# Two transformer blocks in one kernel: four re-orderings, among them the second attention's items in pairs

## What was changed

Four edits of order. The shift's product is made as a row (four column groups in bank 4, copied to SBUF by VectorE), and turned to two columns between the halves of block 11. In the first group of mlp0 the sums stand at j = 0, 1, 4, 5, 6, 7 and the columns at j = 2, 6, 7. `band` is loaded behind pool block 2. In the second attention TensorE's loop steps by two items; ScalarE's and VectorE's loops are unchanged.

```diff
+COLS0 = (2, 6, 7)
...
+        srow = at("srow", [P, BC], F32, A + 75 * KB)
...
                 load(b0 + g, t["w_pool"][g], nk=2)
-                if g == 1:
+                if g == 2:
                     wait_block(sp, FIRST["pool"] - 1)
                     sp.dma_start(band[:], t["band"]).then_inc(band_in, 16)
...
-            def shift_columns(b):
+            def shift_rows(b):
                 pe.wait_ge(raw_full[b % RAW], 16 * (b // RAW + 1))
+                for k in range(KC):
+                    g = k % 4
+                    last = pe.matmul(bank[4][32 * g:32 * g + 32, 0:BC], mod(0, 3, k).to_broadcast([P, 32]), raw[:, b % RAW, k, :], start=(k < 4), stop=(k >= 4))
+                last.then_inc(srow_full, 1)
+
+            def shift_columns():
+                pe.wait_ge(srow_ready, 1)
                 for half in range(2):
-                    for k in range(KC):
-                        last = pe.matmul(bank[4][:, half:half + 1], raw[:, b % RAW, k, P * half:P * half + P], mod(0, 3, k), start=(k == 0), stop=(k == KC - 1))
+                    last = pe.matmul(bank[4][:, BC + half:BC + half + 1], srow[:, P * half:P * half + P], sel[:, 0:1], start=True, stop=True)
                 last.then_inc(ccol_full, 1)
+
+            def behind(b, half):
+                if b == 9 and half == 0:
+                    mod_columns(5)
+                if b == 11 and half == 0:
+                    shift_columns()
 
             for b in range(8, 12):
                 if b == 11:
-                    shift_columns(FIRST["mlp0"])
+                    shift_rows(FIRST["mlp0"])
...
-                        if layer == 0 and j in ((2, 4, 6) if first else (1, 3, 5)):
-                            mod_columns(MOD0 // 2 + (j - 1) // 2, q, 6)
+                        if layer == 0 and j in (COLS0 if first else (1, 3, 5)):
+                            mod_columns(MOD0 // 2 + (COLS0.index(j) if first else j // 2), q, 6)
...
-            for i in range(len(ITEMS2) + 4):
+            for i in range(0, len(ITEMS2) + 4, 2):
                 if i < len(ITEMS2):
                     scores2(i)
+                    scores2(i + 1)
                 if i >= 4:
                     values2(i - 4)
-                if i < len(ITEMS2):
-                    gate_part(i)
-                if 2 <= i <= len(ITEMS2) + 1:
-                    turn2(i - 2)
+                    values2(i - 3)
+                for n in (i, i + 1):
+                    if n < len(ITEMS2):
+                        gate_part(n)
+                    if 2 <= n <= len(ITEMS2) + 1:
+                        turn2(n - 2)
...
                 if b == 11:
+                    dve.wait_ge(srow_full, 1)
+                    dve.tensor_copy(srow[:], bank[4][:, 0:BC]).then_inc(srow_ready, 1)
                     dve.wait_ge(ccol_full, 1)
-                    dve.tensor_copy(ccol[:], bank[4][:, 0:2]).then_inc(ccol_ready, 1)
+                    dve.tensor_copy(ccol[:], bank[4][:, BC:BC + 2]).then_inc(ccol_ready, 1)
...
-                        if layer == 0 and j < 6:
+                        if layer == 0 and (j < 2 or first and j >= 4):
+                            mod_sum(MOD0 + (j if j < 2 else j - 2), q, 6)
+                        elif layer == 0 and not first and j < 6:
                             mod_sum(MOD0 + j, q, 6)
```

More of the change, by code:

```diff
@@ L209, in build_program @@
         ccol_full, ccol_ready = sem("ccol_full"), sem("ccol_ready")
+        srow_full, srow_ready = sem("srow_full"), sem("srow_ready")
         ctx_full, ctx_free = sem("ctx_full"), sem("ctx_free")
@@ L1438, in _ @@
             pe.wait_ge(p_norm, 2 * len(PAIRS))
-            def shift_columns(b):
+            def shift_rows(b):
                 pe.wait_ge(raw_full[b % RAW], 16 * (b // RAW + 1))
+                for k in range(KC):
[4 more added lines that the diff above has]
+                pe.wait_ge(srow_ready, 1)
                 for half in range(2):
-                    for k in range(KC):
-                        last = pe.matmul(bank[4][:, half:half + 1], raw[:, b % RAW, k, P * half:P * half + P], mod(0, 3, k), start=(k == 0), stop=(k == KC - 1))
+                    last = pe.matmul(bank[4][:, BC + half:BC + half + 1], srow[:, P * half:P * half + P], sel[:, 0:1], start=True, stop=True)
                 last.then_inc(ccol_full, 1)
+            def behind(b, half):
[3 more added lines that the diff above has]
+                    shift_columns()
             for b in range(8, 12):
                 if b == 11:
-                    shift_columns(FIRST["mlp0"])
+                    shift_rows(FIRST["mlp0"])
                 product(b, uh, ul, ready=(lambda k: pe.wait_ge(o_lo, max(k - 3, 1))) if b == 8 else None,
-                        after=(lambda half: mod_columns(5) if half == 0 else None) if b == 9 else None)
+                        after=lambda half: behind(b, half))
                 if b % 2:
@@ L1941, in group @@
                             dve.tensor_tensor(al[:, m], v1[:, m % 2], f32(ah[:, m]), ALU.subtract).then_inc(a_lo, 1)
-                        if layer == 0 and j in ((2, 4, 6) if first else (1, 3, 5)):
-                            mod_store(MOD0 // 2 + (j - 1) // 2, q, 6)
+                        if layer == 0 and j in (COLS0 if first else (1, 3, 5)):
+                            mod_store(MOD0 // 2 + (COLS0.index(j) if first else j // 2), q, 6)
                 if layer == 0:
```

## The program it belongs to

```python
# first block, layer 0: mixer (Fourier and neighbourhood attention), then
h = h + g1 * y
h = h + g2 * (maximum(modulate(rms_norm(h, n2), sh2, sc2) @ w1, 0) ** 2) @ w2     # "mlp0"
# layer 1: a pooling mixer ("pool"), then the same kind of MLP ("mlp1")
# sh*, sc*, g* of both layers: silu(c) @ w_mod + b_mod

# second block: sliding window attention with a sink, 16 heads of 64, keys of this and the previous 128 tokens
scores = q @ k.T * scale, masked;  probs = softmax([scores, sink])[..., :-1];  out = probs @ v
...
merged = sigmoid(gate_a) * (y_attn @ w_branch_attn) + sigmoid(gate_b) * (y_hgrn @ w_branch_hgrn)
# w_out, then a gated MLP ("ffn") and a final norm
```

## Baseline

| | us |
|---|---|
| median of 3 runs | 1993.01 (1992.65 to 1993.41) |
| the profiled execution, own time | 1994.16 |
| its span from first to last instruction | 1992.3 |
| TensorE busy in the span | 1952.2 |
| VectorE, ScalarE, GpSimd busy | 978.0, 684.6, 921.6 |
| mean granted TensorE clock | 0.995 |

### Profiler output for the unedited kernel

One profiled execution on the slowest core, in us unless ns is written; L12 is line 12 of the kernel. 1 busy time (PEld: TensorE's weight loads), 2 busy tenths in 40 slices (PEclk: granted clock), 3 DMA queues, 4 the chain that ended last, 5 costly groups with the idle time before them and its releaser, 6 DMA issues. The chain is left out here.

```text
span 1992.3 us, 25763 instructions
## 1 busy us (share of the span) xinstructions
PE 1952.2 (98%) x10116; PEld 1606.3 (81%) x10116; DVE 978.0 (49%) x1471; ACT 684.6 (34%) x904; POOL 921.6 (46%) x699
## 2 busy tenths in 40 slices
PE   8999999999999999999999999999999999999998
PEld 6976788788888778888888767888888888888886
DVE  4667879483846461423334463376663453122123
ACT  4323733122222432222234454365554342212122
POOL 3334365454546434444555223444444565444444
PEclk9999999999999999999999999999999999999999
DMA  8453163444342312222232112212122222222211
GB/s 341 169 171 135 44 232 127 174 176 156 149 165 97 137 64 103 105 85 105 84 105 93 63 43 80 104 66 82 67 84 86 85 91 100 106 86 105 101 68 43
DMA packets 42782, 223.07 MB, mean 112 GB/s; under 512 B 12736, under 2 KB 13248, under 8 KB 17344
## 3 DMA queue, kind: packets, MB, share of 16 engines
q1 hardware_dynamic: 42688, 221.77, 30.7%
HBM read 217.55 MB, written 2.10 MB: 110 GB/s over the span
## 5 line engine op out<-in xcount | busy, mean ns | idle before, releaser
L1001 POOL TENSOR_TENSOR wl<-raw,wh 128x512 fp32r<-128x512 f32 x611 | 840.8, 1407 | 1002.3 <-ACT wh L542 907.0
L1106 PE MATMUL bank<-uh,wh 128*128 128x512 f32 x1432 | 571.0, 399 | 2.3 <-POOL wl L1001 1.1
L1108 PE MATMUL bank<-uh,wl 128*128 128x512 f32 x1432 | 558.6, 390 | 0.0
L1107 PE MATMUL bank<-ul,wh 128*128 128x512 f32 x1432 | 558.5, 390 | 0.0
L542 ACT ACTIVATE wh<-raw 128x2048 fp32r<-128x2048 f32 (+1 forms) x149 | 281.4, 1888 | 575.3 <-PE bank L1108 563.2
L1106 PE MATMUL bank<-ah,wh 128*128 128x512 f32 x848 | 332.3, 392 | 2.5 <-DVE al L1941 2.5
L1108 PE MATMUL bank<-ah,wl 128*128 128x512 f32 x848 | 330.8, 390 | 0.0
L1107 PE MATMUL bank<-al,wh 128*128 128x512 f32 x848 | 330.5, 390 | 0.0
L1106 PEld LDWEIGHTS bank<-uh,wh 128*128 128x128 f32 x1432 | 269.1, 188 | 69.3 <-issue 10.3
L1108 PEld LDWEIGHTS bank<-uh,wl 128*128 128x128 f32 x1432 | 269.2, 188 | 57.1
L1107 PEld LDWEIGHTS bank<-ul,wh 128*128 128x128 f32 x1432 | 269.4, 188 | 56.8 <-issue 3.4
(11 more groups left out here) (269 smaller groups left out, 2087.0 us busy)
## 6 DMA issues: line engine op xcount, KB each, us to landing
raw<-in_w SPq DMA_DIRECT2D x64, 1024.0 KB, 4.9
mraw<-in_w_modr SPq DMA_DIRECT2D x36, 1024.0 KB, 4.8
raw<-in_w_gu SPq DMA_DIRECT2D x22, 1024.0 KB, 4.8
raw<-in_w_hg SPq DMA_DIRECT2D x16, 1024.0 KB, 4.8
raw<-in_w_in SPq DMA_DIRECT2D x8, 1024.0 KB, 9.5
modf<-in_w_modf SPq DMA_DIRECT2D x8, 1024.0 KB, 20.2
raw<-in_w_out SPq DMA_DIRECT2D x8, 1024.0 KB, 5.2
raw<-in_w_dn SPq DMA_DIRECT2D x8, 1024.0 KB, 4.8
```

The source lines that it names most:

```text
L1001: pool.tensor_tensor(wl[:, slot, c + k:c + k + 2], raw[:, b % RAW, k:k + 2], f32(wh[:, slot, c + k:c + k + 2]), ALU.subtract).then_inc(spl ...
L1106: pe.matmul(out, ah_, bh, start=first, stop=False)
L1107: pe.matmul(out, ah_, bl, start=False, stop=False)
L1108: return pe.matmul(out, al_, bh, start=False, stop=last)
```

## Timing with the edit

Change in run time: +0.2%.

The changed kernel takes 1997.61 us, the median of 13 runs (1994.64 to 2001.76), and the kernel before took 1993.41 on the same chip (13 runs, 1990.52 to 1997.18). The ratio is 1.002, with a 95% interval of 1.0012 to 1.0029: 2.4 to 5.8 us slower. The forecast was 3.5 us slower. The profiled span grew from 1992.3 to 1997.8 us.

The account below looks back on a forecast made before the run. TensorE, busy 98% of the span, was taken to bound the kernel. The terms −2.2 − 4.1 − 2.4 + 12.2 = +3.5 us, on the median of 1993.01, gave 1996.5 us, range 1991 to 2003.

Parts of the forecast that it names:

- The pairs' loss of 12.2 us: Second attention: round trips from turn through ScalarE's exp and copy set the pace; loss 12.2 us, bounds gain 9, loss 14.
- borders' price: Second attention: a border between matmul shapes costs about 0.15 us; pairing removes four of eight, 0.6 us per pair.
- rival 1: Second attention: fewer shape borders win if round trip minus cover is under 0.3 us; 1975 us, chance 0.07.
- The shift columns, 2.2 us: Around block 11: sixteen passes replace 32 one-column ones and the slow clock behind them goes; gain 2.2 us.
- The sums, 4.1 us: First group of mlp0: moving two sums removes a 2.51 us wait and 1.7 of slow clock; gain 4.1 (2.5 to 4.2).
- The band, 2.4 us: Pool start: loading band one block later gains 1.5 us of start and 0.9 of clock, 2.4 (1.0 to 3.5).
- the collision: Pool norm: VectorE and GpSimd sharing a port pair would fit the first `ul`; part of the 1.5 us, not needed.
- The head gains 0.1: Second attention, from its first scores to item 0's turn: 0.1 us gained.
- Rival 2: Second attention: clock falls behind close waits at pairs with splits, three places, 5 to 10 us; 2001.5 to 2006.5, chance 0.13.
- Rival 3: Block 11 or pool stage stays slow, so the three gains are 2 to 4 us less; 1998.5 to 2000.5, chance 0.17.
- rival 4: Second attention: some waits overlap, so pairs lose only 5 to 9 us; 1989.5 to 1993, chance 0.13.
- my case: Whole kernel: the main forecast, three gains and the pairs' loss, 1994.5 to 1998.5 us, chance 0.50.

Follow-up runs that it names:

- copy-first kernel: Changed kernel with ScalarE's copy of item i - 2 put ahead of the exp of item i; 1975.13 us, ratio 0.9904 to the kernel before.
- order in between: Changed kernel with TensorE's pair order scores, scores, gate part, turn, values, values, gate part, turn; 1981.14 us, ratio 0.9937 to the kernel before.
- row early: Changed kernel with ScalarE's copy ahead of the exp and VectorE's row copy ahead of the sum of 15; 1973.66 us, ratio 0.9895 to the kernel before.

## Looking back

### Why the prediction came out as it did

It had 1996.5 us and +3.5; measured are 1997.61 and +4.2 (2.4 to 5.8 by the ratio). The steps:

- **The pairs' loss of 12.2 us, by the chain through ScalarE: right, and shown.** The 14 steps had 100.3 and took 99.76, 12.11 more than before (12.65 forecast). First turn to second had 2.69 and took 1194.16 − 1191.48 = 2.68; 1.97 for n = 2 took 1187.05 − 1185.08 = 1.97. Second turn to the next pair's had 4.46 and took 4.43; with a weight split 2.93 and 5.42 took 2.92 and 5.38. Link by link from 1191.48: exp after 0.69 (forecast 0.72), copy after 1.26 (1.26), turn after 0.73 (0.71). The copy put first takes all of it away, and so does an order with more cover. The tail had 8.3 and took 8.26. One sign was drawn wrong: TensorE waits not at nearly every turn but only at the second turn of each pair, 0.2, 0.7 or (with a split) 1.1 us. At values it waits 0.5 (1.4 with a split) in every other pair; in the others 0.24 us is hidden inside a merged row, 1.31 us for two values from 1195.78 where the copy-first kernel has 1.07. "VectorE adds nothing" holds: four of the second turns are released by VectorE's `pn`, but the one at 1180.65 comes 2.68 us behind its first, as the one at 1194.16 does that waits for `pT`.
- **The borders' price, 0.15 each: right; their count: wrong.** I said that a pair removes four borders of eight, 0.6 us. By my own rule that turn and gate part have none between them, single items have six (scores to values, values to gate, turn to scores, twice) and the pair three. Measured is 0.46 a pair, 0.154 a border, 7.4 us over 16 pairs and not 9. The order in between has four borders by this count, which with its 1.56 us of waits in the steps (1.19 for `pT`, 0.37 for a gate sum of VectorE) gives 85.84 − 14 × 2 × 0.154 + 1.56 = 83.1; it took 83.44. The miscount did not touch the forecast, which took the chain, but rival 1's time should have been 1977. The timeline of the change shows the free border: a turn of four transposes starts at 1162.57 and the gate part's first matmul at 1162.92. The Trainium skill, TensorEngine Tiling (Array Packing), "Key Properties", says that a change of tiling mode drains the array; by that rule grouping gains, and these runs agree, with 0.154 us each, where nothing else binds; that the price is a drain, no run here isolates.
- **Rival 1's point of decision: right.** It decides when the round trip fits the cover. In the change it does not, and with the copy first it does: 1975.13.
- **The shift columns, 2.2 us: right.** a-b is 2.1 to 2.2 us shorter in every kernel with this edit (3.4 with the row early). VectorE's copy took 0.41 (0.4 taken) and came when the old one had, if the 0.77 us are taken off by which all stood earlier in this profile; TensorE came 0.3 to 0.4 later than I had it, so the wait is 1.05 and not 1.3 to 1.4; and the clock was full behind it. The old passes had a slow stretch behind them in all five profiles that contain them, and no profile without them has it.
- **The sums, 4.1 us: mis-sized in this profile, at 2.76.** The `al` wait is gone, but the slow stretch was not its consequence alone. Each of the five profiles with the old sums has exactly one slow stretch in mlp0's first group: three at 353 behind 2.5 us of waiting, two at 328 with 1.07 us of waiting later. With the edit, four of eight have one at 328 and four none. From b to mlp0's last product it is 333.0 with the old sums and the stretch at 353, 332.0 with the one at 328, and with the edit 330.2 to 330.3 with a stretch and 328.6 to 328.7 without, so the stretch costs 1.6 us and the edit gains 2.8 or 4.4 on the kernel before as first profiled. The term "with it the slow stretch behind it, 1.7" took one execution's clock for the kernel's; the 4.1 in all is near what executions without a stretch give (4.4). Alone this edit gives 3.6 us (1.6 to 5.6).
- **The band, 2.4 us: not shown by the time, 2.98 in the profile.** ScalarE's wait and TensorE's 2.23 us ahead of the first product are gone. So is the collision: the first `ul` took 1.31 us before, beside a `wl` of GpSimd at 668.70, and takes 0.75, like the others, in the profiles of the change and of the band edit alone, where `wl` is through ahead of it. But the clock's part, let through at 0.9, is 2.3 us in c-d, all or nothing: 32.87 to 33.08 in the four profiles with 1.97 to 2.37 us of idle TensorE ahead of the first product, 30.55 to 30.57 in all nine with 0.8 or less. From mlp0's last product to mlp1's first it is 41.84 before, 37.9 with the band edit and no slow stretch near 660, and 38.7 to 38.9 in the six profiles with both: 3.9 or 3.0 to 3.2, so the term was too small. The sums edit alone has the short c-d too (0.79 us idle), but there a slow stretch at 661 had TensorE late with the work ahead of the pool; in one profile it stays open whether the edit or that execution's clock spared it. How the band edit alone comes to no gain is only partly clear: in its profile 1.5 us go in the head and 0.8 in the tail, both behind slow stretches. How often these come, and the rest, stays open.
- **"The head gains 0.1": wrong, it lost 1.6.** It is no work of the pairs: three kernels with single items have it, at 7.85 to 7.87, and pairs without the three edits have 6.39. It is a slow stretch behind e, in five of 13 profiles. What decides it is open: two kernels that reach e at 1105.13 and 1105.71 differ in it.
- **Rival 2, the clock falls in the pairs: not seen.** From 1114 to 1222 both profiles of the change have full clock, with waits of up to 1.4 us. Three other profiles have a slow stretch in the tail, one of them with the old order (band alone, at 1212). **Rival 3, the three gains fall short:** its direction came true, 7.0 for 8.7, though by other stretches than it named, and within the interval of 4.8 to 9.4. **The chances** don't add up: rival 4 and six tenths of my case are 0.13 + 0.30 = 0.43 and not 0.48. The forecast and its range don't use them.

The profile's own account from before to after, up to the first product behind the attention: −0.77 ahead of the change, −2.15, −2.76, −2.98, −0.07 to e, +1.64 head, +12.11 steps, −0.49 tail, together +4.53. Against the terms that is 1.3 missing in mlp0 and 1.7 in the head, and 0.8 ahead of the change, 0.6 at the band and 0.5 in the steps the other way. The sum is right because the largest term is, and because the smaller misses partly cancel. That second part is luck: the clock stretches that fell in the profiled execution made several of them.

### What to carry to other kernels

When TensorE's order is changed to group equal shapes, write down for each result that comes back through another engine the round trip and the TensorE work that lies behind its start. Here the grouping saved 0.46 us a pair and cost 1.3 ((12.11 + 6.47) / 14), until the copy on ScalarE was put ahead of work that did not need to be there first; then the same grouping gave 6.5 us. And take the clock's part of a gain as won only if several profiles of the same code have that slow stretch: pair it with what stands ahead of it (one-column passes, five of five profiles with them and none of eight without) before it goes into a sum.

### What the runs showed of the hardware

- A slow-clock stretch that costs 1.7 us came behind 3.5 us of one-column matmuls in all five profiles (once a double one, 3.4 us). Inside it TensorE is at the lower of its two levels, 1.2 and not 2.4 GHz: in the kernel before, matmuls of 512 columns start 0.43 us apart behind 281.42 and 0.23 apart again behind 285.07; the 0.55 to 0.6 of the windows is a mean with full clock at their edges. Behind a 1.12 us wait for `wl` near 328 it came in six of 13 profiles, and behind 1.05 to 1.08 us ahead of the second attention's first scores in five. The same code had it in one execution and not in the next.
- Time lost to the clock upstream can shrink a wait downstream: with the stretch at 328, the 2.5 us wait for `al` was 1.07, in both profiles that show it.
- An idle TensorE of 2 us ahead of the pool's first product was followed by 2.3 us lost in four profiles of four, one of 0.8 us or less by none in nine. What decides whether the other stretches come is open.
